# The first slot of a two-layer hybrid decoder gets an order of its own, with part of the second tile's mixer in it

**Trace summary.** How to read it: one execution, slowest core, us unless ns; L and a number is a source line. 1 busy time by engine, 2 the same in 40 slices (tenths; PEclk the granted TensorE clock), 3 DMA queues, 4 the chain that set the end, 5 groups by cost and what they waited for, 6 DMA issues and landing times.

```text
span 1706.2 us, 37916 instructions; the slowest of 8 cores (1696.5 to 1706.2 us)
## 1 busy us (share of the span) xinstructions
PE 1605.0 (94%) x14064; PEld 1293.4 (76%) x14064; DVE 840.1 (49%) x1790; ACT 745.1 (44%) x1173; POOL 516.4 (30%) x966
## 2 busy tenths in 40 slices
PE   5656999999999999999999999999999999999995
PEld 3434877888878887888778888788877888788884
DVE  5635654435643565355653656534654455535312
ACT  2545356333555325543345335554255533464111
POOL 2401433323234332323423243122233422222220
PEclk9957999999999999999999999999999999999998
DMA  9933998986669968648957698577597974535542
GB/s 219 243 71 105 199 195 177 157 206 208 169 139 196 272 173 207 152 147 240 235 155 170 197 226 199 103 134 225 160 193 175 209 250 141 149 114 166 173 132 95
DMA packets 127059, 301.69 MB, mean 177 GB/s; under 512 B 23424, under 2 KB 36864, under 8 KB 126592
## 3 DMA queue, kind: packets, MB, share of 16 engines
q0 software_dynamic: 90688, 246.67, 60.1%
q1 hardware_dynamic: 36192, 52.60, 9.9%
HBM read 289.30 MB, written 70.97 MB: 211 GB/s over the span
## 4 chain that ended last, share of the span: by engine, by line
PE 82%; ACT 5%; DMA 4%; DVE 4%; issue 2%; SPq 2%; POOL 0%; DVEq 0%; ACTq 0%; POOLq 0%
PE pf L95 52%; PE pm L95 29%; ACT L101 3%; DMA WR<-w_in_u 3%; SPq L131 2%; DVE NTMP L112 1%; ACT RSTM L101 1%; DMA UDX<-FFR 1%; ACT TMPF L101 1%; DVE FFR L104 1%; DMA WR<-w_down_u 1%; DMA XB<-xT 0%; DVE XB L104 0%; ACT FFR L101 0%; DVE HF L112 0%
## 5 line engine op out<-in xcount | busy, mean ns | idle before, releaser
L95 PE MATMUL pf<-HF,WR 128*128 128x272 bf16 x5632 | 675.8, 279 | 7.4 <-ACT TMPF L101 6.7
L95 PEld LDWEIGHTS pf<-HF,WR 128*128 128x128 bf16 x5632 | 546.4, 98 | 118.2 <-issue 16.9
L131 POOL DMA_DIRECT2D WR<-wb x530 | 284.7, 539 | 749.5 <-PE pf L95 483.3
L95 PE MATMUL pf<-ACTB,WR 128*128 128x272 bf16 x2816 | 333.3, 279 | 0.2 <-DMA WR<-w_down_u 0.2
L95 PEld LDWEIGHTS pf<-ACTB,WR 128*128 128x128 bf16 x2816 | 274.4, 98 | 52.3 <-issue 1.9
L95 PE MATMUL pm<-H,WR 128*128 128x272 bf16 x2240 | 272.4, 280 | 18.2 <-DMA WR<-w_in_u 5.0
L104 DVE TENSOR_TENSOR ACTB<-pf,TMPF 128x544 bf16<-128x544 f32 x176 | 127.4, 724 | 295.7 <-PE pf L95 216.6
L95 PEld LDWEIGHTS pm<-H,WR 128*128 128x128 bf16 x2240 | 216.5, 98 | 70.2 <-issue 30.9
L101 ACT ACTIVATE TMPF<-pf 128x544 f32<-128x544 f32 x176 | 109.7, 623 | 308.6 <-PE pf L95 277.2
L101 ACT ACT_TABLE_LOAD x116 | 148.8, 1283 | 72.8 <-PE pm L95 41.3
L101 ACT ACTIVATE MR<-pm 128x544 f32<-128x544 f32 (+4 forms) x184 | 94.7, 524 | 184.9 <-PE pm L95 184.6
(11 more groups left out here) (124 smaller groups left out, 1312.9 us busy)
## 6 DMA issues: line engine op xcount, KB each, us to landing
WR<-wb POOLq DMA_DIRECT2D x498, 256.0 KB, 3.8
wb<-WR POOLq DMA_DIRECT2D x158, 256.0 KB, 7.3
WR<-w_down_u POOLq DMA_DIRECT2D x64, 256.0 KB, 5.9
WR<-w_gate_u POOLq DMA_DIRECT2D x43, 256.0 KB, 6.4
WR<-w_up_u POOLq DMA_DIRECT2D x43, 256.0 KB, 6.7
WR<-w_in_u POOLq DMA_DIRECT2D x40, 256.0 KB, 9.7
XB<-xT SPq DMA_DIRECT2D x32, 272.0 KB, 9.8
x<-FFR SPq DMA_DIRECT2D x32, 272.0 KB, 10.3
```

The costliest lines, as they stand in the source:

```text
L95: return Ins(self.h and self.h.matmul(out, lhsT=lhsT, rhs=rhs, start=start, stop=stop))
L131: return Ins(self.h and self.h.dma_start(out=out, in_=in_))
```

**Old kernel.**

| | us |
|---|---|
| time, median of 3 | 1704.07 (1703.01 to 1704.48) |
| span of the profiled execution, slowest core | 1706.2 |
| spans of its eight cores | 1696.5 to 1706.2 |
| PE busy | 1605.0 (94%) |
| DVE busy | 840.1 (49%) |
| ACT busy | 745.1 (44%) |

**Computes.**

```python
for l in range(DEPTH):
    h = rmsnorm(x, norm_mix_pre[l])
    (a_b, a_c, a_u, b_p, c_q, c_f, c_i, c_g, d_a, d_g) = jnp.split(h @ w_in[l], N_BLOCKS, axis=-1)
    ya, buf = causal_dwconv(a_c * a_u, s_conv[:, l], conv_w[l])
    ya = a_b * ya
    ...
    yc, st = hgrn2(c_q, c_f, c_i, c_g, lower[l], s_hgrn[:, l], hgrn_norm[l])
    ...
    u = d_a * jax.nn.sigmoid(d_g)
    yd, buf = causal_dwconv(u, s_conf[:, l], conf_dw[l])
    yd = jax.nn.silu(layernorm(yd + conf_b[l], conf_ln_g[l], conf_ln_b[l]))
    ...
    mix = jnp.concatenate([ya, yb, yc, yd], axis=-1) @ w_out[l]
    x = x + rmsnorm(mix, norm_mix_post[l])
    h = rmsnorm(x, norm_ffn_pre[l])
    ff = (jax.nn.silu(h @ w_gate[l]) * (h @ w_up[l])) @ w_down[l]
    x = x + rmsnorm(ff, norm_ffn_post[l])
```

**Modification.** Slot 0 gets a written order for each of the three engines (`FIRST`). The projections of the recurrence (`cf`, `cq`, `v`) and of the long convolution (`dg`, `da`) come first, the others between the chunks of the recurrence. The second tile's first norm and ten of its projections (words with `+`: `ac`, `au`, `ab`, `dg`, `da`, two each) come into slot 0, with the VectorE work that follows them, and leave slot 1. So that this is free of conflicts, the first tile's scratch for the short convolution and the pooling moves to `ACTB`, the moved norm uses the feed-forward's `SQF` and `RSTF`, the moved projections use the `pf` banks, and several waits are added for steps after the first. The places of slots 1 and 2 are new. The second tile is loaded after the last projection `v` of the first instead of after its norm. What each operation computes stays as it was.

```diff
+FIRST = {
+    "PE": (
+        "stats.1 cf.0 cq.0 dg.0 v.0 cf.1 da.0 cq.1 dg.1 v.1 v.2 da.1 ac.0 ca.0 au.0 ca.1 "
+        "ac.1 ab.0 cb.0 ca.2 au.1 ab.1 cb.1 bp.0 cv.0 cv.1 ca.3 cb.2 ca.4 cb.3 bp.1 ln1 "
+        "gg.0 cb.4 gg.1 bw.0 bw.1 hn +stats.1 wo.0 wo.1 wo.2 +ac.0 +au.0 wo.3 wo.4 wo.5 wo.6 "
+        "wo.7 stats.2 +ab.0 +ac.1 +au.1 +ab.1 stats.3 +dg.0 +da.0 +dg.1 +da.1 "
+    ),
+    "ACT": (
+        "sq.0 sq.1 sq.2 sq.3 stats.1 cq.0 cf.0 cf.1 v.0 dg.0 p1b.0 p1b.1 cq.1 p1c.0 v.1 p1c.1 "
+        "p1d.0 p1d.1 v.2 dg.1 ca.0 ac.0 ca.1 cb.0 ca.2 ac.1 +sq.0 cv.0 cb.1 bp.0 zb.0 cv.1 "
+        "ca.3 cb.2 ca.4 +sq.1 zb.1 +sq.2 cb.3 bp.1 ln1 gg.0 ln2 gg.1 cb.4 hq +sq.3 bw.0 "
+        "ln4 bw.1 hn +stats.1 wo.0 wo.1 wo.2 wo.3 wo.4 +ac.0 wo.5 wo.6 wo.7 stats.2 r2.0 r2.1 "
+        "r2.2 r2.3 r2.4 +ac.1 r2.5 r2.6 r2.7 r2.8 stats.3 +dg.0 +dg.1 "
+    ),
+    "DVE": (
+        "dw h.0 h.1 h.2 h.3 p1a p1b.0 p1b.1 p1c.0 p1c.1 k1 da.0 da2.0 p1d.0 p1d.1 da.1 "
+        "s0 ca.0 au.0 ab.0 ca.1 ab2.0 cb.0 au.1 ab.1 cb.1 ca.2 da2.1 bp.0 ab2.1 pa.0 ca.3 "
+        "cb.2 ca.4 cb.3 pb.0 bp.1 ln1 pa.1 pb.1 ln2 cb.4 ln3 hn hm +h.0 +h.1 +h.2 "
+        "+h.3 +au.0 +ab.0 +ab2.0 r2.0 r2.1 r2.2 r2.3 r2.4 r2.5 r2.6 r2.7 +au.1 +ab.1 +ab2.1 h3.0 "
+        "r2.8 h3.1 +da.0 h3.2 +da.1 h3.3 "
+    ),
+}
+EARLY = ("ac", "au", "ab", "ab2", "dg", "da")
+BEFORE = ("sq", "h", "ac", "au", "ab", "ab2", "dg", "da")
+
+
+def first_steps(engine):
+
+    out = []
+    for word in FIRST[engine].split():
+        tile = int(word[0] == "+")
+        name, *index = word.lstrip("+").split(".")
+        out.append((name, tile) + tuple(int(i) for i in index))
+    return out
...
+    if g == 1:
+        st = [step for step in st if step[0] not in BEFORE and step != ("stats", 1, 1)]
...
-        "90000a0050002360a0432221031203208a00000000005000000000000000",
-        "0d0000000000000000050000a005000290a0432221031230208a00000050",
+        "40130574042314412400b001000022000012110012000200031001120000",
+        "010011051110200220000000900403018273333130131230107440114511",
...
-        "900000e010002090a0405040203020508020202010200600000000000000",
-        "009000000000101010105000e0001000b0a0405040200802000a03030205",
+        "601131318721208300127010210000121015000011100005100000110020",
+        "020010211210111300200005313011064930381000320611041413330210",
...
-        "06020803030601070c0404030202050b0002020102030000000000000000",
-        "01020201020600000000020209030106080c040403020000000000000000",
+        "040470608004161420350041102000101001100000001005020000001004",
+        "1001102002014010002130022502040414b1064111200200120200030001",
...
-        mix = (tail_steps(i - 2) if i >= 2 else []) + (mixer_steps(i) if i < 2 * NTILE else [])
+        mix = first_steps(engine) if i == 0 else (tail_steps(i - 2) if i >= 2 else []) + (mixer_steps(i) if i < 2 * NTILE else [])
...
+        class Home:
+
+            def __init__(self, abuf, aoff, bbuf, boff, moff, toff, size):
+                self.ACT, off = carve(abuf, aoff, [W], F32, size)
+                self.UAp, off = carve(abuf, off, [2, 514], F32, size)
+                self.UAs, off = carve(abuf, off, [2, 4, 10], F32, size)
+                self.ACC, off = carve(abuf, off, [2, 512], F32, size)
+                self.ACCS, self.aend = carve(abuf, off, [2, 32], F32, size)
+                self.PBp, off = carve(bbuf, boff, [2, 527], F32, size)
+                self.T1, off = carve(bbuf, off if toff is None else toff, [527], F32, size)
+                self.T2, off = carve(bbuf, off, [527], F32, size)
+                self.PBs, off = carve(bbuf, off if moff is None else moff, [2, 4, 23], F32, size)
+                self.T1s, off = carve(bbuf, off, [4, 23], F32, size)
+                self.T2s, off = carve(bbuf, off, [4, 23], F32, size)
+                self.T16, off = carve(bbuf, off, [16], F32, size)
+                self.PL, _ = carve(bbuf, off, [2, W], BF16, size)
...
+        STEADY = Home(FFR, 0, MR, 0, off_tf, off_tl, 8 * W)
+        ABUF = ACTB[:].rearrange("p k n -> p (k n)").bitcast(F32)
+        FIRST = Home(ABUF, 0, ABUF, 4 * W + 8 * (514 + 40 + 512 + 32), None, None, 11 * W)
...
+        def home(g):
+            return FIRST if g == 0 else STEADY
...
-        def spare(g):
-            return fbank if g == 0 else mbank
+        def spare(g, kind):
+            return fbank if g == 0 or (g == 1 and kind in EARLY) else mbank
...
-                proj(g, ("in", 2 + c), ("Ac", g, c), (2, 0)[c], act_done, ("ac", g, c))
+                proj(g, ("in", 2 + c), ("Ac", g, c), (2, 0)[c], act_done, ("ac", g, c), spare(g, "ac"))
...
-                    act.act(SQM[:, k], XB[g % 2][:, k], AF.Square).then_inc(act_done, ("sq", 1, g, k))
+                    act.act((SQF if g == 1 else SQM)[:, k], XB[g % 2][:, k], AF.Square).then_inc(act_done, ("sq", 1, g, k))
...
-                if kind == 1 and g > 0:
+                if kind == 1 and g > 1:
                     act.wait_ge(dve_done, ("HF", g - 1, 7))
+                if kind == 4 and g == 0:
+                    act.wait_ge(dve_done, ("H", 1, 7))
...
-                act.wait_ge(dve_done, ("plend", g, 1))
+                if g > 0:
+                    act.wait_ge(dve_done, ("plend", g, 1))
...
+                    dve.wait_ge(pe_done, ("Fu", g - 1, 21))
...
-            sp.wait_ge(dve_done, ("H", 0, 7))
+            sp.wait_ge(pe_done, ("V", 0, 2))
```

More of the change, by code:

```diff
@@ L407, in build_program, with carve @@
         IDB, OBB = IDOB[:, 0, :], IDOB[:, 1, :]
-        def carve(buf, off, shape, dt):
+        def carve(buf, off, shape, dt, size=8 * W):
             n = 1
@@ L413, in carve @@
             n32 = (n * (4 if dt == F32 else 2) + 3) // 4
-            assert off % 4 == 0 and off // 4 + n32 <= 8 * W, (off, shape)
+            assert off % 4 == 0 and off // 4 + n32 <= size, (off, shape)
             ap = buf[:, off // 4: off // 4 + n32]
@@ L457, in build_program @@
         OSQ, off = carve(MR, 0, [2, W], BF16)
+        STEADY = Home(FFR, 0, MR, 0, off_tf, off_tl, 8 * W)
+        ABUF = ACTB[:].rearrange("p k n -> p (k n)").bitcast(F32)
+        FIRST = Home(ABUF, 0, ABUF, 4 * W + 8 * (514 + 40 + 512 + 32), None, None, 11 * W)
+        UDp, off = carve(FFR, STEADY.aend, [2, 542], BF16)
+        UDs32, off = carve(FFR, off, [2, 4, 38], F32)
+        SIG, off = carve(FFR, off, [W], F32)
+        Z, off = carve(FFR, 0, [2, W], F32)
+        PROD, _ = carve(FFR, off, [4, 8, 31], F32)
+        D1, off = carve(FFR, off, [W], F32)
+        D2, off = carve(FFR, off, [W], F32)
+        def home(g):
+            return FIRST if g == 0 else STEADY
         ZB = SQM[:, 0:4]
@@ L559, in stats @@
                 f = mbank.take(pe, ("nst", kind, g), 2 if kind in (3, 4) else 0, 2, act_done, ("ln", kind, g))
-                src = SQF if kind == 4 else SQM
+                src = SQF if kind == 4 or (g == 1 and kind == 1) else SQM
                 for k in range(8):
@@ L614, in gg @@
             def gg(g, p):
-                proj(g, ("in", 14 + p), ("G", g, p), (0, 2)[p], act_done, ("sg", g, p))
+                proj(g, ("in", 14 + p), ("G", g, p), (0, 2)[p], act_done, ("sg", g, p), spare(g, "gg"))
             def ln1(g):
@@ L764, in sq @@
                     act.wait_ge(x_in[g % 2][k], ("x", g))
-                    act.act(SQM[:, k], XB[g % 2][:, k], AF.Square).then_inc(act_done, ("sq", 1, g, k))
+                    act.act((SQF if g == 1 else SQM)[:, k], XB[g % 2][:, k], AF.Square).then_inc(act_done, ("sq", 1, g, k))
             def stats(g, kind):
-                R = RSTF if kind == 4 else RSTM
+                R = RSTF if kind == 4 or (g == 1 and kind == 1) else RSTM
                 act.wait_ge(pe_done, ("nst", kind, g))
-                if kind == 1 and g > 0:
+                if kind == 1 and g > 1:
                     act.wait_ge(dve_done, ("HF", g - 1, 7))
+                if kind == 4 and g == 0:
+                    act.wait_ge(dve_done, ("H", 1, 7))
                 if kind == 2:
@@ L789, in ac @@
                         act.wait_ge(x_out[k], ("x", g - 2))
-                act.act(halves(ACT_[:]), ps_all(mbank.of(("Ac", g, c))), AF.Copy).then_inc(act_done, ("ac", g, c))
+                act.act(halves(home(g).ACT[:]), ps_all(spare(g, "ac").of(("Ac", g, c))), AF.Copy).then_inc(act_done, ("ac", g, c))
             def bp(g, c):
-                f = mbank.of(("Bp", g, c))
+                f = spare(g, "bp").of(("Bp", g, c))
                 act.wait_ge(pe_done, ("Bp", g, c))
-                act.act(halves(PBp[:, c, 15:527]), ps_prompt(f), AF.Copy).then_inc(act_done, ("pbp", g, c))
-                act.act(by_seq(PBs[:, c, :, 15:23]), ps_samples(f), AF.Copy).then_inc(act_done, ("pb", g, c))
+                if g > 0:
+                    act.wait_ge(dve_done, ("x2", g - 1, 7))
+                act.act(halves(home(g).PBp[:, c, 15:527]), ps_prompt(f), AF.Copy).then_inc(act_done, ("pbp", g, c))
```

(75 more changed lines are left out.)

59 lines of the change are left out of this document (19 added, 40 removed).

**Effect.** Change in run time: +0.29%.

The changed kernel takes 1708.68 us (median of 8), against 1703.62 for the kernel before run beside it: a ratio of 1.0029 (95% interval 1.0019 to 1.004), so it is slower by 0.3%. The forecast was 1673 us. The profiled execution after has a span of 1706.3 us. Some executions of every kernel here are some per cent longer while half of the chip is granted a lower clock: the ratios leave these out, the medians in us don't.

The account below looks back on a forecast made before the run. TensorE bounds from about 160 us; before, loads, recurrence chain, norms and a lower clock. 19 us (first feed-forward slot) plus net 12 us (before it) make 31: 1704 - 31 = 1673 us, between 1660 and 1690 in 8 of 10 cases.

Parts of the forecast that it names:

- 12 us shorter: Slot 0: output projection some 19 us earlier, less what was inserted, nets 12 us; the feed-forward starts near 148 us.
- Slot 1 shortens by 19 us: First feed-forward slot: ten projections and one norm (176 matmuls, 20.7 us) leave; with short stalls, 19 us gained.
- The output projection starts near 98 us: Slot 0: DMA engines, full up to 90 us, keep the output projection from starting much before 98 us.
- The chunks of the recurrence run between the projections: Slot 0: with the recurrence's inputs first, its chunks run between the other projections, no longer after all of them.
- The new order of the first tile brings 19 us: Slot 0: recurrence inputs first let the output projection start some 19 us earlier than its 117.37 us.
- The second tile's work makes the stretch from the output projection to the feed-forward 6 to 8 us longer: End of slot 0: two projections between output blocks (4 us) and VectorE work around the residual loop (2 to 4 us).
- The third slot keeps its order "or nearly so" and gives nothing: Slots from the third on: they keep their order or nearly so, and give nothing.

**Why the prediction was wrong.**

The forecast was 1673 us, 31 us faster. Measured was a kernel 0.3% slower (1708.68 against 1703.62 us). The main cause: the gain of 19.7 us in slot 1 is real, and it is given back by slot 0, which becomes 13.4 us longer instead of 12 us shorter, because the long convolution's input comes no earlier, and by slot 2, whose new places cost 8.1 us. (Slot 0 ends with the first feed-forward matmul, slots 1 and 2 each with the last norm of a tile.) With the convolution's input made earlier and slot 2 in its old places the same kernel took 1690.59 us, 0.9928 of the kernel before.

- **Slot 1 shortens by 19 us, since ten projections and a norm leave it: right in size, in part by luck.** It went from 199.2 to 179.5 us (medians of eight cores). The loads kept up at a DMA share of 0.86 between 160 and 365 us, though that is 176 us of transfers and not the 162 that were counted on. But the norm's 16 matmuls never were in this slot: in the kernel before they ran from 155.43 us, ahead of the first feed-forward matmul. Twelve projections left it and not ten, worth 22.3 us at 1.86 us each (240 such matmuls take 27.96 us), so some 3 us were lost on the way.

- **The output projection starts near 98 us: wrong, and the largest miss.** It started at 122.5 us, 24.5 us later. The step that failed says that with the recurrence's inputs first only the loads remain as a limit. The loads were not the last to end. The long convolution was: its input is made by VectorE behind the recurrence's decay, then spread by 32 transfers that one queue issues one after another in 23 us, then waited for. The trace of the kernel before had this chain in plain sight (a wait of 4.66 us for `UDX`, the spread input, ahead of the second convolution, 32 issues over 24.16 us), and the prediction counted only the DMA engines' load. After the change the issues start 7.5 us earlier, but right behind the second tile's load on the same queue, and land after 12.0 to 17.7 us instead of 5.1 to 7.0. The second convolution stays where it was, at 87.5 us (87.7 before). With the input alone made earlier (the engines that make it take it first, and the load stands in its old place) it started at 77.6 us, the output projection at 110.6, and the kernel was 9.5 us faster than with the change. That is 11.9 of the 24.5 us. The other 12.6 us lie in a term that the prediction put at nothing, the work from the second convolution to the output projection: 28.4 us in the kernel before, 33.0 us here, with VectorE as the chain and the first tile's pooling (some 9 us) moved into it. No run takes this part away.

- **The chunks of the recurrence run between the projections: right for the first three of five.** The first chunk starts at 54.9 us instead of 82.5. The last two stand behind the convolutions in TensorE's order and wait with them. The Trainium skill, "TensorE: Matmul & The Clock Gate", section "Step-by-step: what each phase is for", says that weight loads may be pulled ahead but matmuls stay in program order; the trace agrees, as chunk 3, which needs nothing from the convolutions, starts at 91.94 us behind both of them. With the convolutions put behind the chunks the output projection started at 113.7 us instead of 122.5, at an unchanged start of the convolutions (86.8 us). That edit and the earlier input don't add: with both, and slot 2 in its old places, the output projection came at 116.4 us.

- **The new order of the first tile brings 19 us: wrong.** With the new order and the later load of the second tile, and that tile's work back in slot 1, the output projection started at 117.5 us (116.1 before), and the kernel took 1706.86 us, ratio 1.0022. The order with that load brings nothing. The second tile's work ahead of the output projection accounts for the 5 us between 117.5 and 122.5 us, its norm among it: TensorE takes 3.79 us for the sums and 1.10 us of waiting follow.

- **The second tile's work makes the stretch from the output projection to the feed-forward 6 to 8 us longer: right in size, by luck.** It went from 42.3 to 49.3 us (122.5 to 171.8). Two projections came into it that weren't counted (3.7 us), and the second tile's norm sums, with a wait of 2.25 us ahead of them and 4.44 us long in the kernel before, left it, which wasn't counted either.

- **The third slot keeps its order "or nearly so" and gives nothing: wrong.** Its places are all new in the diff, and it took 206.0 us instead of 197.9. The third tile's first norm came ahead of that tile's data: ScalarE waited 6.0 us for it, TensorE 3.7 us for ScalarE, and then 48 matmuls took 8.16 us where they take 5.72 at full clock. With the old places of this slot alone put back it took 197.9 us again and the kernel 1699.8 us, ratio 0.9982.

The time missed its forecast by 36 us. The two wrong terms are 24.5 and 8.1 us, together more than the forecast gain of 31 us. The timed difference (5 us) is larger than the 3.3 us by which the median core is behind at the start of slot 3. The time is that of the slowest core, and the cores of the changed kernel lie 13 us apart (median of its eight executions), those of the kernel before 4.5 us (24 executions). The two profiled executions have equal spans only because one core of the one before, at 1706.2 us, stands apart from the rest (1696.5 to 1700.5); the median core took 1700.0 us before and 1703.6 after.

What stays open: how many of the 9.5 us that the earlier input brought come from the order on VectorE and how many from the load's place; whether the order gains with the load in its old place; what the pooling's new place costs; and how the 8.1 us divide between idle time, the clock and late weights.

**What to carry to other kernels.**

Before a stretch is reordered, list every input of the step that ends it, and find for each which queue or engine delivers it last; a full DMA share names one limit and hides a serial chain of small transfers behind one queue. A load moved later can land in front of a more urgent one on the same queue, and then delays it by its own issues; here the landings behind it were twice as long too. When a diff changes a table of an order, each row of it is a change of its own: cost it by the wait that it moves, here a norm moved ahead of the load that it reads. And work that ran early and beside the loads, here the pooling, can join the chain that sets the time when an order moves it back (read from a trace here, not run).

**What the runs showed of the hardware.**

Small transfers from one on-chip buffer to another (33.8 KB each) landed in 5.1 to 7.0 us in the kernel before and in 5.7 to 9.5 us with the input earlier, but in 12.0 to 17.7 us where they were issued right behind 2.2 MB of loads on the same queue. Busy DMA engines don't explain it: their share was 1.0 to 1.1 while the transfers were issued in all three. On every core of the four kernels with the load right ahead the median landing took 11.7 to 16.0 us, and on every core of the four where the last issue of the load ended 6.7 us or more ahead of the first transfer 5.6 to 7.8 us. After the change it fell along the 32 transfers, from 17.3 us for the first eight to 13.1 for the last nine. The order on VectorE differs between these kernels too, and no run moves the load alone. Landing time isn't a property of the transfer alone. The Trainium skill, "DMA: Bandwidth & Descriptors", section "Anatomy of one DMA — SWDGE (gpsimd) path", fits 2.0 us plus the bytes over 436 GB/s per transfer, by which these would take an estimated 2.1 us; these come by SyncE's queue and not that path, no run here has one alone, and the measured times are 2.4 to 8.5 times as long.

A wait of some microseconds costs more than itself: behind 3.7 us of waits in slot 2 the next 48 matmuls took 8.16 us instead of 5.72, the granted clock of the 20 us around them being

```profile
380.00:400.00 20.00, 15.86 (x109) 11.40 (x108) 4.64 (x7) 8.28 (x11) 5.38 (x11) 0.83 0.67 226
```

where the 20 us ahead of them had 1.00.
